# A weight tile's split moved behind attention, two branch weights split early, and row sums reordered in the last feed-forward turn

### Which function is being tuned?

```python
h = rmsnorm(x, norm1_g[layer]) * (1 + sc1) + sh1
proj = h @ w_in_l
q = apply_axial_rope(q_heads(proj, q_norm_g[layer]), rope)
k, v = kv_heads(proj[..., OFF_K:OFF_G], k_norm_g[layer])
k = apply_axial_rope(k, rope)
attn = latent_attention(q, jnp.concatenate([k, kc], axis=1), jnp.concatenate([v, vc], axis=1))
x = x + g1 * merge_branches(proj, attn, lp)
h2 = rmsnorm(x, norm2_g[layer]) * (1 + sc2) + sh2
x = x + g2 * channel_mixer(h2, layer, ffn_w1, ffn_w3, ffn_w2, moe_router, moe_w1, moe_w3, moe_w2)
...
def merge_branches(proj, attn, lp):
    ...
    merged = sum(jax.nn.sigmoid(proj[..., OFF_G + i * D_MODEL:OFF_G + (i + 1) * D_MODEL]) * br
                 for i, br in enumerate((f, cv, pl, at)))
    return merged @ lp['w_out']
```

### Which lines change?

The split of `gate02` leaves the attention loop and stands at step 0 behind it, on both engines. ScalarE splits the branch weights of steps 0 and 1 directly behind attention; VectorE takes the low part of the first before its last copy of values, and that of the second right behind. At step 1 the branch weight of step 2 comes first and then two gate tiles, and the two gate rows of layer 1 are read a step later. In the last feed-forward turn the first pair of row sums stands ahead of the split of the down weights; the gains and the split of the next layer's first tile stand at the end.

```diff
 # ScalarE, attention_half
                 for u in range(len(units) + 4):
-                    if u == LATE_SPLIT:
-                        split(layer, TILE_NO["P1"] + TILE_RING)
...
                 branch_split(0)
+                branch_split(1)
                 for step in range(STEPS):
...
-                    split(layer, TILE_NO[f"gate{i}{j}"] + TILE_RING)
-                    if step + 1 < STEPS:
-                        branch_split(step + 1)
-                    if layer and step < 2:
-                        b = filled(act, layer, f"gate_row{step}")
...
+                    if step == 0:
+                        split(layer, TILE_NO["P1"] + TILE_RING)
+                    elif step == 1:
+                        branch_split(2)
+                        split(layer, TILE_NO[f"gate{i}0"] + TILE_RING)
+                        split(layer, TILE_NO[f"gate{i}1"] + TILE_RING)
+                    else:
+                        split(layer, TILE_NO[f"gate{i}{j}"] + TILE_RING)
+                        if step + 1 < STEPS:
+                            branch_split(step + 1)
+                    if layer and 1 <= step < 3:
+                        b = filled(act, layer, f"gate_row{step - 1}")
...
 # VectorE, attention_half
                 for u in range(len(units) + 7):
-                    if u == LATE_SPLIT:
-                        split(layer, TILE_NO["P1"] + TILE_RING)
...
+                    if u == len(units) + 6:
+                        branch_split(0)
                     if u >= 10 and u % 4 == 2:
                         keep_values((u - 10) // 4)
...
-                branch_split(0)
+                branch_split(1)
...
-                    split(layer, TILE_NO[f"gate{i}{j}"] + TILE_RING)
-                    if n + 1 < STEPS:
-                        branch_split(n + 1)
+                    if n == 0:
+                        split(layer, TILE_NO["P1"] + TILE_RING)
+                    elif n == 1:
+                        branch_split(2)
+                        split(layer, TILE_NO[f"gate{i}0"] + TILE_RING)
+                        split(layer, TILE_NO[f"gate{i}1"] + TILE_RING)
+                    else:
+                        split(layer, TILE_NO[f"gate{i}{j}"] + TILE_RING)
+                        if n + 1 < STEPS:
+                            branch_split(n + 1)
...
 # VectorE, the feed-forward turn
             def turn(i, last=False, first=False, second=False):
+                if last:
+                    mod_pair(i, 0)
                 dve.wait_ge(S("ffn_high_ready"), 3 * i + 3)
                 tt(f2l[:, :, :], f2, f2h[:, :, :].bitcast(F32), ALU.subtract).then_inc(S("ffn_low_ready"), 1)
                 for s in range(2):
-                    if last:
-                        mod_pair(i, s)
                     if last and s:
-                        dve.wait_ge(S("mod_pair_kept"), F_TILES)
-                        gains(1, "norm1")
-                        gains(1, "norm2")
-                        split(1, 0)
+                        mod_pair(i, 1)
...
                 if last:
+                    dve.wait_ge(S("mod_pair_kept"), F_TILES)
+                    gains(1, "norm1")
+                    gains(1, "norm2")
+                    split(1, 0)
                     return
```

More of the change, by code:

```diff
@@ L55 @@
 TILE_RING = 3
-LATE_SPLIT = 10
 MOD_FIRST = 2 * KD
@@ L1627, in attention_half @@
                         fn(sg[:, step % 2, 0:N], b[:, 0:N], ACT.Sigmoid).then_inc(free(layer, f"gate{i}{j}"), 1)
-                    split(layer, TILE_NO[f"gate{i}{j}"] + TILE_RING)
-                    if step + 1 < STEPS:
-                        branch_split(step + 1)
-                    if layer and step < 2:
-                        b = filled(act, layer, f"gate_row{step}")
-                        fn(gate_row[:, step * 512:(step + 1) * 512], b[:, :], ACT.Copy).then_inc(free(layer, f"gate_row{step}"), 1)
+                    if step == 0:
[10 more added lines that the diff above has]
+                        b = filled(act, layer, f"gate_row{step - 1}")
+                        fn(gate_row[:, (step - 1) * 512:step * 512], b[:, :], ACT.Copy).then_inc(free(layer, f"gate_row{step - 1}"), 1)
                     if (bi, j) == (0, 5):
@@ L2140, in keep_values, with branch_split @@
                         .then_inc(free(layer, f"V{v}"), 1)
+                def branch_split(n):
+                    nxt("branch_high")
+                    k = BRANCH_K[BRANCH_ORDER[n // KD]]
+                    tt(branch_tile(W_low, layer, n), branch_tile(W, layer, n), branch_high[n % 2][:, 0:k, :].bitcast(F32),
+                       ALU.subtract).then_inc(S("branch_low"), 1)
                 def source_low(out_, in_, high):
@@ L2175, in tap @@
                         step(stt(out=dst, in0=src, scalar=w, in1=dst, op0=ALU.mult, op1=ALU.add), lag=1)
[L2177 to L2182, removed]
                 def merged_split(j):
```

### What did one profiled run look like?

One profiled execution on the slowest core, in us unless ns is written; L12 is line 12 of the kernel. 1 busy time (PEld: TensorE's weight loads), 2 busy tenths in 40 slices (PEclk: granted clock), 3 DMA queues, 4 the chain that ended last, 5 costly groups with the idle time before them and its releaser, 6 DMA issues.

```text
span 2094.0 us, 28617 instructions
## 1 busy us (share of the span) xinstructions
PE 2036.6 (97%) x10142; PEld 1694.1 (81%) x10142; DVE 1729.5 (83%) x2186; ACT 1189.4 (57%) x1464; POOL 105.1 (5%) x129
## 2 busy tenths in 40 slices
PE   8998999999999999889999999999999999999997
PEld 6875788889888888868997888888888888888886
DVE  7785876898767677887866999899999999998996
ACT  3346223435332332554466777777777777777774
POOL 0000000010000000200000000010100000010000
PEclk9999999999999999999998999999999999999999
DMA  8501234462544444313456999999999999999994
GB/s 335 176 11 51 101 115 139 146 232 108 191 160 168 165 151 166 117 72 118 180 192 251 384 381 387 375 385 377 368 389 379 389 372 388 376 377 386 357 400 156
DMA packets 80271, 521.86 MB, mean 249 GB/s; under 512 B 9154, under 2 KB 9282, under 8 KB 25796
## 3 DMA queue, kind: packets, MB, share of 16 engines
q1 hardware_dynamic: 64660, 468.43, 58.5%
q0 software_dynamic: 15536, 52.44, 7.7%
HBM read 514.01 MB, written 6.82 MB: 249 GB/s over the span
## 4 chain that ended last, share of the span: by engine, by line
PE 85%; DVE 10%; issue 2%; DMA 2%; ACT 2%; POOL 0%; SPq 0%; DVEq 0%; ACTq 0%; POOLq 0%
PE bank L1252 10%; PE bank L1251 10%; PE bank L1250 10%; PE bank L1273 5%; PE bank L1271 5%; PE bank L1272 5%; PE bank L902 4%; PE bank L904 4%; PE bank L903 4%; DVE tile_low L1931 2%; PE bank L1077 2%; PE bank L1076 2%; PE bank L1078 2%; PE bank L1125 2%; PE bank L1134 2%
## 5 line engine op out<-in xcount | busy, mean ns | idle before, releaser
L1381 ACT ACTIVATE down_high<-W 128x1024 fp32r<-128x1024 f32 x220 | 233.1, 1067 | 123.6 <-PE bank L1273 123.5
L1868 DVE TENSOR_TENSOR up_b_low<-W,up_b_high 128x2048 fp32r<-128x2048 f32 x112 | 256.7, 2292 | 55.4 <-ACT up_b_high L1374 55.4
L1875 DVE TENSOR_TENSOR down_low<-W,down_high 128x1024 fp32r<-128x1024 f32 x220 | 267.0, 1224 | 18.6 <-ACT down_high L1381 1.6
L1862 DVE TENSOR_TENSOR up_a_low<-W,up_a_high 128x2048 fp32r<-128x2048 f32 x112 | 255.9, 2285 | 0.0
L902 PE MATMUL bank<-h_high,tile_high 128*128 128x512 f32 (+1 forms) x672 | 228.2, 340 | 1.7 <-DVE tile_low L1931 1.6
L903 PE MATMUL bank<-h_low,tile_high 128*128 128x512 f32 (+1 forms) x672 | 226.8, 338 | 0.0
L904 PE MATMUL bank<-h_high,tile_low 128*128 128x512 f32 (+1 forms) x672 | 226.8, 337 | 0.0
L1374 ACT ACTIVATE up_b_high<-W 128x2048 fp32r<-128x2048 f32 x112 | 213.7, 1908 | 0.0
L1368 ACT ACTIVATE up_a_high<-W 128x2048 fp32r<-128x2048 f32 x112 | 213.4, 1906 | 0.1
L1271 PE MATMUL bank<-down_high,mact_high 128*128 128x512 f32 x440 | 182.2, 414 | 0.4 <-DVE down_low L1875 0.4
L1252 PE MATMUL bank<-up_b_low,gathered_high 128*128 128x512 f32 x448 | 175.0, 391 | 0.0
(11 more groups left out here) (359 smaller groups left out, 4462.3 us busy)
## 6 DMA issues: line engine op xcount, KB each, us to landing
W<-in_moe_up SPq DMA_DIRECT2D x224, 1024.0 KB, 7.4
W<-in_moe_down SPq DMA_DIRECT2D x112, 1024.0 KB, 7.2
W<-in_w_mod_later POOLq DMA_DIRECT2D x80, 512.0 KB, 3.8
W<-in_ffn SPq DMA_DIRECT2D x33, 1024.0 KB, 4.8
W<-in_attn_blocks SPq DMA_DIRECT2D x24, 1280.0 KB, 6.0
W<-in_attn_blocks SPq DMA_DIRECT2D x22, 1024.0 KB, 5.7
W<-in_attn_blocks SPq DMA_DIRECT2D x8, 1536.0 KB, 6.6
shift_tiles<-in_w_mod_first SPq DMA_DIRECT2D x8, 512.0 KB, 14.0
```

Source lines behind the costliest of these rows:

```text
L1862: tt(al[u][:], raw_a[u].rearrange("p (k n) -> p k n", k=KD // 2), ah[u][:].bitcast(F32), ALU.subtract) \
L1868: tt(bl[u][:], raw_b[u].rearrange("p (k n) -> p k n", k=KD // 2), bh[u][:].bitcast(F32), ALU.subtract) \
L1875: tt(cl[:, h, :], raw_c[u][:, h * D:(h + 1) * D], ch[:, h, :].bitcast(F32), ALU.subtract) \
```

### What were the times without the change?

| what | value |
|---|---|
| time, median of three runs | 2096.69 us (2095.06 to 2097.68) |
| profiled execution: its time, its span | 2096.02 us, 2094.0 us |
| TensorE matmuls busy | 2036.6 us (97%) |
| VectorE busy | 1729.5 us (83%) |
| ScalarE busy | 1189.4 us (57%) |
| chain that ended last | TensorE 85%, VectorE 10%, DMA 2%, ScalarE 2%, issue 2% |

### Faster or slower?

The edit saved 0.93% of the run time.

| | time, median | ratio to before (95% interval) |
|---|---|---|
| before | 2097.10 us (2095.06 to 2097.68, 4 runs) | |
| after | 2076.56 us (2075.63 to 2078.16, 4 runs) | 0.9907 (0.9895 to 0.992) |

The change takes 20.5 us off the medians; by the ratio it is 19.5 us (16.8 to 22.0). The profiled executions have spans of 2094.0 and 2074.6 us, so the two traces have 19.4 us to account for. VectorE and ScalarE do the same work as before: 1728.3 and 1190.0 us busy, with the same instruction counts. TensorE's busy time falls from 2036.6 to 2027.5 us for the same 10142 matmuls, so 9.1 of the 19.4 us are time in which TensorE counts as busy, and the rest is idle time.

The account below looks back on a forecast made before the run. The prediction took TensorE, busy 97% of the span, as the bound. It summed 8.8 + 2.7 + 1.6 + 3 + 1 = 17.1 us, less about 2 us for new waits, leaving 15 us: 2081.5 us, range 2075 to 2089.

Parts of the forecast that it names:

- the main cause: Attention: the scores matmul is held by the attention output copy, 8.8 us in two pieces, with the tile split behind it.
- a DMA of 5.95 us stands before the split: Layer 0 attention, unit 10: ScalarE sits in the tile split until the weight block lands (5.95 us); softmax stands meanwhile.
- The clock after the stalls: Attention: TensorE comes back from the stall at half speed, put at 2.7 us in the first layer, 1.6 in the second.
- the attention term: Attention of both layers: 8.8 us of scores waits, plus 2.7 and 1.6 us of slow matmuls, can be won.
- the 2 us held back for new waits: Softmax on VectorE, close behind TensorE, will keep some of the gain as new short waits, about 2 us.
- 3 us were forecast: Behind attention, both layers: early branch splits take most of 5.1 us of waits; 3 us counted because of the moved split.
- the moved split would stand before the first projection: Behind attention: the moved tile split, 1.1 us on VectorE, stands behind the first gated product, before the first projection.
- 1 us was forecast: Last feed-forward turn: up to 2.2 us can be won; VectorE has the same work before the norm, so 1 us.

### Why the prediction came out right, and where its terms were off

The prediction was 2081.5 us with a range of 2075 to 2089 us; the measured time is 2076.56 us, inside the range, near its fast end. It forecast 15 us and 20.5 us came, with the main cause named rightly and several terms of the sum off. Of the 19.4 us between the two traces, 13.0 us lie in the two attentions, 3.9 us in the way from there to the gate tile, and 2.7 us in two later stages that vary as much in kernels whose code there is the same. That last part is not shown to be the edit's. Beside the other runs the kernel before took 2095.26 and 2096.03 us, by which the change would be worth 18.7 and 19.5 us.

**The main cause is the tile split inside attention.** It is worth 13 of the 19.4 us between the two traces: attention of layer 0 went from 68.7 to 59.7 us, that of layer 1 from 39.4 to 35.4 us. With the split moved and the branch splits and row sums left as before, both attentions shrank by just these amounts (2084.71 us against 2095.26 us); with everything changed but the split put back, both were as long as before (2087.99 us).

**In layer 0 the split stood waiting for a weight block.** The prediction read this from the chain, in which a DMA of 5.95 us stands before the split. Not all of that was lost: ScalarE itself waited 3.64 us for it, and VectorE 6.57 us for ScalarE's half, as two lines of the engines' timelines before show, and softmax, which needs both engines, stood with them:

```profile
162.44 1.06 ACT L1513 ACTIVATE tile_high<-W 128x1024 fp32r<-128x1024 f32 x1 [3.64 <-DMA W<-in_attn_blocks]
...
163.53 1.23 DVE L1931 TENSOR_TENSOR tile_low<-W,tile_high 128x1024 fp32r<-128x1024 f32 x1 [6.57 <-ACT tile_high L1513]
```

With the split at unit 20 in layer 0 alone, still inside the loop, all 9.0 us came back (2085.27 us against 2095.26 us). How the 9.0 us divide between the block and the split's own length is open: nothing had the block landed at unit 10 of layer 0, and in layer 1 a split at unit 10 with its block landed still cost 4.0 us. The Trainium skill, PSUM — Partial Sum Buffer, section Engine vs sequencer instructions, says that the queues of ScalarE and VectorE are strictly in order; the trace agrees, as the next maximum stood behind the waiting split for those 6.6 us.

**In layer 1 it was the split's own length.** Its block had landed: ScalarE went from its last unit straight into the split, as this line of VectorE's timeline in the trace of before shows with its wait for ScalarE:

```profile
932.96 1.23 DVE L1931 TENSOR_TENSOR tile_low<-W,tile_high 128x1024 fp32r<-128x1024 f32 x1 [2.69 <-ACT tile_high L1513]
```

2.69 us of standing and 1.23 us of work are 3.9 us, and the attention lost 4.0 us; on TensorE they show as a wait of 2.0 us and 16 value matmuls that took 1.7 us longer. With the split at unit 14 in layer 1 alone it kept 3.3 of the 4.0 us. Why the same wait of VectorE costs nothing at unit 20 of layer 0 was not tried by itself. Gate matmuls between the units are not enough for it, as unit 14 of layer 1 has them too and TensorE still waited 2.1 us there; in layer 0 the softmax rows from unit 16 on are also only half as long.

**The clock after the stalls was read rightly.** The prediction counted 2.7 and 1.6 us for matmuls that took twice as long behind a stall. Over these matmuls the granted clock was 0.50 and 0.51 of full speed, and it is 1.00 at the same work after the change; 16 value matmuls went from 3.61 and 3.55 us to 1.88 us. The Trainium skill, TensorE: Matmul & The Clock Gate, section What's actually happening, has TensorE's clock at two levels, 1.2 and 2.4 GHz, set by how busy the engine has been of late; the halved speed behind the waits agrees with these two levels. In the first expert, told below, the clock fell while TensorE counts as busy in the rows.

**The step that failed on the attention term: the 2 us held back for new waits.** The prediction took 2 us off because softmax would keep some of the gain. The scores' wait fell from 8.8 to 0.7 us and no other wait of TensorE rose in attention, so 0.7 us were kept. The 8.1 us of waiting that went and some 4.4 us of slow matmuls are 12.5 of the 13.0 us; that 8.8 + 2.7 + 1.6 = 13.1 us, without any deduction, comes still closer is partly luck.

**Behind attention, 3 us were forecast and 3.9 us came.** The way from the last value matmul to the first gate tile went from 6.7 to 4.0 us in layer 0 and from 5.9 to 4.7 us in layer 1. Layer 1's steps behind it took 0.9 us less (145.6 to 144.7 us), but kernels whose code there is that of before took between 144.1 and 145.6 us, so this is not shown to be the change's. The forecast that the moved split would stand before the first projection and cost part of the gain was right: with the split left in attention and the branch weights split early, the way was 3.2 and 3.5 us. Early branch splits without the moved tile were thus worth 5.9 us in the two layers, and 2.0 us of that were given back.

**In the last feed-forward turn 1 us was forecast and none came.** The wait of 2.2 us did go. But the norm's squares are summed on GpSimd behind it; the first sum was ready only about 0.9 us earlier, counted from the last turn's first output matmul, and TensorE waited 2.7 us for it in place of 0.7 us. The norm's matmuls then took 1.97 us at half speed, as the chain after shows:

```profile
830.99 1.10 PE bank L696 x2
832.09 0.87 PE bank L698 x2
```

The stretch from layer 0's first gate tile to layer 1's scores is 702.5 us in both traces, and with the row sums reordered alone the ratio was 0.9997 (0.9987 to 1.0007).

**1.8 us between the traces cannot be laid to the edit.** From the last output matmul to the end the two traces differ by 1.8 us, and the code of that stage is the same. It goes with the granted clock of 20 us in the first expert. With 0.83 there the stage took 987.8 us (the kernel before), 988.0 us (the split moved alone) and 987.9 us (the split put back); with 0.91 it took 986.0 us (the whole change), 986.3 us (the row sums reordered alone) and 986.5 us (layer 1's split at unit 14); with 1.00 it took 984.9 us (layer 0's split at unit 20). Kernels with and without each part of the edit stand on both sides, and why the dip is shorter in one trace than in another stays open.

The parts add up within the runs' noise: by the ratios the split moved alone gave 0.51% and all the rest without it 0.38%, together 0.89%, against 0.93% (0.80 to 1.05%) for the whole change. By the traces one piece is missing from the parts: 1.4 us of slow gate matmuls behind the remaining 2.3 us wait in the run with the move alone, which the whole change does not have, as it removes that wait as well.

### What carries over to other kernels?

Work that waits for a transfer must not stand in the queue of an engine that others depend on: look in the chain for a DMA inside a loop that needs no data from it, and put that work behind the point where the data surely has landed. In layer 0 ten units later in the same loop were enough; in layer 1, where the data had landed, four units later saved only 0.7 of 4.0 us, so a split between units can also cost by its own length. When a stall of TensorE goes, count the slow matmuls behind it as well as the wait; here they were 4.3 of 13 us. A wait taken from one engine is won only if no other chain (here GpSimd's sums of squares) ends at nearly the same time.

### What did the hardware show beyond that?

The clock did not answer to waits of one length alike. Behind the wait of 2.3 us for the second branch weight in layer 0 the gate matmuls took 0.23 us each in the kernel before (granted clock 1.00); with the split moved alone the first of them took 0.43 us, at a granted clock of 0.52. Behind a wait of 2.0 us in layer 1 the 16 value matmuls took 3.55 us in place of 1.88 us. A small wait can so cost about as much again, or nothing, and one trace alone does not tell which.

The dip in the first expert came without any wait: TensorE counts as busy for all 20 us in the trace of before, and the clock still fell to 0.50, from about 1145.5 to 1152 us. What TensorE did before it fell is in its timeline: 32 matmuls of three columns each, for 4.1 us.

```profile
1142.17 4.11 PE L1214 MATMUL bank<-R,Pm 128*128 128x3 f32 x32
```

In six of the seven traces the clock fell during or soon after these 32 matmuls, and the first large matmuls behind them took 0.63 us in place of 0.39 us; with layer 0's split at unit 20 it did not fall. A busy share near 100% in the rows does not tell that the clock is full.
